# Where the quarters of each weight tile lie in DRAM: one decoder layer on eight cores

## The chip, the cores and the metric

The kernel runs on the 8 cores of one Trainium2 chip. Each core is given its own copy of its inputs in DRAM and runs the same program on its own share of the work; the cores exchange nothing. The metric is the device time, in microseconds, of the slowest core in one execution.

## The reference, cut to what matters

One layer (DEPTH = 1) of a hybrid decoder runs on a sequence of 256 positions with 1024 features, in float32. Index 0 takes the sparse-attention mixer; a SwiGLU channel mixer follows it.

```python
mod = silu(c) @ ada_w + ada_b                       # 1024 x 6144
sh_m, sc_m, g_m, sh_f, sc_f, g_f = split(mod, 6)
h = rms_norm(x, norm_mix_w) * (1 + sc_m) + sh_m
y = nsa_mixer(h, w_in, cmp_pos, cmp_w1, cmp_w2, qk_norm, w_out)
x = x + g_m * y
h = rms_norm(x, norm_ffn_w) * (1 + sc_f) + sh_f
x = x + g_f * ((silu(h @ w_gate) * (h @ w_up)) @ w_down)   # hidden width 2816
```

The mixer projects `h` with `w_in` to queries and three pairs of keys and values, makes compressed keys and values through a small network with weights `cmp_w1`, attends in three branches (compressed, selected blocks, window), weighs the branches with gates, and projects with `w_out`. Every weight is used for a few rows of activations only, and each core reads some 69 MB of weights.

## The kernel before, in words

A core owns 64 query positions (one of four groups) and one half of the 1024 output columns. It needs most of the weights whole, so nearly all of its input is one long stream of weight tiles.

**The stream.** `stream_plan` (line 71) writes out by hand the order of 74 tiles: 63 of 128 partitions x 2048 floats, which is 1 MB and 8 KB for each partition, one of 128 x 384 floats (`gates`), and ten of 128 x 512 floats (`down_end`, 256 KB each, 2 KB for each partition). `STREAM_AT[n]` (line 107) is the running sum of the widths, so tile n begins `P * STREAM_AT[n]` floats into the DRAM tensor `stream`. The host packs that tensor in `lay_out` (lines 1136 to 1139).

**The ring.** In SBUF the tiles go through `ring`, 14 slots of 1 MB (`NSLOT`). The SyncE queue (lines 299 to 321) issues the DMAs in the order of the plan: for tile n it first waits until the tile that held the slot before (n - 14) has been used (semaphores `used`, `mod_used`, `v_used`), for some late tiles also until an earlier tile has landed (`landed_first`, line 99), and then issues one DMA, which adds 16 to the slot's semaphore `slot_in`.

**The layout within a tile.** `QUAD` is 4. Partition p = 4a + b of a tile (a from 0 to 31, b from 0 to 3) lies in quarter b of the tile's megabyte, at row a of that quarter. The four partitions 4a to 4a + 3 thus lie a quarter of a tile apart: 256 KB in a 1 MB tile, 64 KB in a `down_end` tile. The rows 4a + b and 4(a + 1) + b are neighbours in DRAM. The DMA walks a, then b, then the row:

```python
at = P * STREAM_AT[n]
rows = dram["stream"][0, at:at + P * width].rearrange("(b a w) -> a b w", b=QUAD, w=width)
sp.dma_start(ring[:, n % NSLOT, 0:width], rows).then_inc(slot_in[n % NSLOT], 16)
```

**The users.** VectorE multiplies the modulation tiles (`mix`, `ffn_mod`, `gm`, `gf`) by the conditioning vector and sums them, two instructions for each tile (line 561 in `modulate`). TensorE uses the other tiles as the moving operand of float32 matmuls: `project` (line 797) for keys and values, `col_tiles` (line 773) for queries, `w_out`, the SwiGLU rounds (`half_round`) and the down projection (`down`), line 871 for the compression network, line 892 for the gates, and line 1068 for the last two tiles. Each user waits on the slot's semaphore and adds to `used` or its relatives when it has done with a tile. Activations, softmax and small scalings lie on ScalarE, VectorE and GpSimd between these.

**The other transfers.** `x_nat` comes as two halves of 512 KB, from SyncE and ScalarE, `small` as 121 KB from ScalarE, and the result leaves as two DMAs of 64 KB at the end.

Of the kernel before, what the change touches and what calls it, by code (L numbers as in the profile page):

```python
# [24 lines left out]
P = 128  # L25
# [40 lines left out]
def head_of(i, hp, t):  # L66

    return (2 * (i // 2) + hp) * HG + 2 * (i % 2) + t
# [30 lines left out]
def landed_first(n):  # L99

    name, j, _ = PLAN[n]
    if name == "down_end":
        return n - (j + 3 if j < 4 else j + 2 if j < 7 else j + 1 if j == 7 else 7 if j == 8 else 6)
    return n - 3 if name in ("gate2", "up2") or name == "down" and j else None


STREAM_AT = [sum(width for _, _, width in PLAN[:n]) for n in range(len(PLAN) + 1)]
QUAD = 4
# [16 lines left out]
def trunk_kernel(nc, dram):  # L125
    with ExitStack() as ctx:
# [149 lines left out]
        def done(name):  # L276

            return max(at_n for (n, _), at_n in USED_AT.items() if n == name) + 1
# [20 lines left out]
        @block.sync  # L299
        def _(sp):  # L300
            sp.dma_start(x_nat[:, 0, :], dram["x_nat"][0:P, :]).then_inc(x_in[0], 16)
            for n, (name, j, width) in enumerate(PLAN):
                if n >= NSLOT:

                    before = PLAN[n - NSLOT][0:2]
                    if before[0] == "v":
                        sp.wait_ge(v_used, before[1] + 1)
                    elif before[0] in MODS:
                        sp.wait_ge(mod_used, MOD_AT[before] + 1)
                    else:  # L310
                        sp.wait_ge(used, USED_AT[before] + 1)
                if landed_first(n) is not None:

                    m = landed_first(n)
                    sp.wait_ge(slot_in[m % NSLOT], 16 * (m // NSLOT + 1))
                at = P * STREAM_AT[n]
                rows = dram["stream"][0, at:at + P * width].rearrange("(b a w) -> a b w", b=QUAD, w=width)
                sp.dma_start(ring[:, n % NSLOT, 0:width], rows).then_inc(slot_in[n % NSLOT], 16)  # L318
            sp.wait_ge(out_ready, 1)
            sp.dma_start(dram["result"][:, P:2 * P], out_sb[:, P:2 * P]).then_inc(out_done, 16)  # L320
            sp.wait_ge(out_done, 32)
# [756 lines left out]
def lay_out(inputs):  # L1078

    a = {n: np.asarray(w) for n, w in inputs.items()}  # L1080
    ada, ada_b, w_in, w_out = a["ada_w"][0], a["ada_b"][0], a["nsa_w_in"][0], a["nsa_w_out"][0]

    def tiles(w, per):

        k = w.shape[0] // P
        return np.ascontiguousarray(w.reshape(k // per, per, P, -1).transpose(0, 2, 1, 3).reshape(k // per, P, -1))

    def columns(vec):

        return vec.reshape(-1, P).T  # L1090

    heads = [[head_of(i, hp, t) for i in range(NBLK) for hp in range(2)] for t in range(2)]
    q_cols = np.concatenate([np.arange(h * DK, h * DK + DK) for t in range(2) for h in heads[t]])
    gate_cols = np.array([QD + 6 * KV + br * H + h for t in range(2) for br in range(3) for h in heads[t]])
    out_rows = np.concatenate([np.arange(h * DK, h * DK + DK) for pr in range(NP) for i2 in range(2) for t in range(2)
                               for h in (head_of(2 * pr + i2, hp, t) for hp in range(2))])
    f_rows = np.concatenate([np.arange(FT * t + P * b, FT * t + P * b + P) for b in range(NFB) for t in range(2)])
    kv_cols = {"c": (0, 1), "k": (2, 4), "v": (3, 5)}
    kv_cols = {n: np.concatenate([np.arange(QD + KV * j, QD + KV * j + KV) for j in js]) for n, js in kv_cols.items()}
    cw1 = a["nsa_cmp_w1"][0].reshape(2, 2, STRIDE, DK, P).transpose(0, 1, 3, 2, 4).reshape(2, P, STRIDE * P)  # L1100
    cmp_pos = a["nsa_cmp_pos"][0].reshape(2, 2, STRIDE, DK).transpose(1, 3, 0, 2).reshape(P, 2 * STRIDE)
    cmp_w2 = a["nsa_cmp_w2"][0].transpose(1, 0, 2).reshape(P, 2 * DK)
    qk = np.tile(a["nsa_qk_norm"][0].T, (2, 1))
    slopes = np.array([[2.0 ** (-8.0 * (head_of(m // 2, m % 2, t) + 1) / H) for m in range(STEPS)] for t in range(2)], np.float32)

    shared = {"cw1": np.ascontiguousarray(cw1)}
    by_half = []
    for half in range(HALVES):
        own = [512 * half + 256 * t + np.arange(256) for t in range(2)]
        other = [512 * (1 - half) + 256 * t + np.arange(256) for t in range(2)]  # L1110
        order = np.concatenate([own[0], other[0], own[1], other[1]])
        own = np.concatenate(own)
        w_in_rows = w_in[order]
        m = dict(shared)

        mod_cols = {"mix": (D + order, order), "ffn_mod": (4 * D + order, 3 * D + order)}
        mod_cols = {n: np.stack([w.reshape(KD, P) for w in cols], 1).reshape(-1) for n, cols in mod_cols.items()}
        mod_cols.update(gm=2 * D + order, gf=5 * D + own)
        for name, cols in mod_cols.items():
            m[name] = tiles(ada.T[cols], 2)  # L1120
        m["ck"] = tiles(w_in_rows[:, np.concatenate([kv_cols["c"], kv_cols["k"]])], 2)
        m["v"] = tiles(w_in_rows[:, kv_cols["v"]], 4)
        m["q"] = tiles(w_in_rows[:, q_cols], 2)
        m["gates"] = tiles(w_in_rows[:, gate_cols], KD)
        m["w_out"] = tiles(w_out[out_rows][:, order], 2)
        for name, w in (("gate", a["ffn_w_gate"][0][order]), ("up", a["ffn_w_up"][0][order])):
            for r, n in enumerate(ROUNDS):
                n0 = sum(ROUNDS[:r])
                by_k = tiles(np.concatenate([w[:, FT * t + n0:FT * t + n0 + n] for t in range(2)], 1), KD)[0]
                m[f"{name}{r}"] = by_k.reshape(P, -1, SLOT).transpose(1, 0, 2)  # L1130
        down = a["ffn_w_down"][0][f_rows][:, own]
        m["down"], m["down_end"] = tiles(down[0:4 * NDOWN * P], 4), tiles(down[4 * NDOWN * P:], 1)
        m["x_nat"] = np.ascontiguousarray(a["x"][0][:, order])
        m["table"] = [columns(a["c"][0]), columns(a["norm_mix_w"][0][order]), columns(a["norm_ffn_w"][0][order]),
                      *(columns(ada_b[mod_cols[n]]) for n in ("mix", "ffn_mod", "gm", "gf")), qk, cmp_pos, cmp_w2]
        stream = np.empty((1, P * STREAM_AT[-1]), np.float32)
        for n, (name, j, width) in enumerate(PLAN):
            by_place = m[name][j].reshape(P // QUAD, QUAD, width).transpose(1, 0, 2)
            stream[0, P * STREAM_AT[n]:P * (STREAM_AT[n] + width)] = by_place.reshape(-1)
        m = {"stream": stream, **{n: m[n] for n in ("x_nat", "table")}}  # L1140
        by_half.append(m)

    cores = []
    for core in range(CORES):
        group, half = divmod(core, HALVES)
        m = dict(by_half[half])
        positions = np.tile(np.arange(TQ * group, TQ * group + TQ, dtype=np.float32), 2)[:, None]
        first = np.full((P, 1), TQ * group, np.float32)
        m["small"] = np.ascontiguousarray(np.concatenate([positions, first, np.repeat(slopes, TQ, 0)] + m.pop("table"), 1))
        cores.append(m)  # L1150
    return cores
# [19 lines left out]
```

## Time and profile before

| what | value |
|---|---|
| median of 2 runs (lowest to highest) | 225.15 us (223.93 to 226.36) |
| the profiled execution | 224.22 us |
| its span on the slowest core (core 7) | 222.5 us |
| spans of the eight cores | 219.5 to 222.5 us |
| TensorE busy, share of the span | 164.3 us, 74% |
| VectorE busy | 104.7 us, 47% |
| ScalarE busy, GpSimd busy | 38.8 us, 17%; 29.4 us, 13% |
| read from HBM by core 7 | 70.05 MB, 315 GB/s over the span |
| share of the 16 DMA engines, SyncE's queue | 94.3% |

The span runs from the first to the last instruction of the slowest core; the profiled execution took 1.7 us more than that span. Busy shares are of that one core. The share of a DMA queue is the time that its packets took, as a share of the span of 16 DMA engines. A packet here is one contiguous row: 8 KB in the 63 large tiles.

### The profile page before, as it was taken

The page shows a single profiled execution, that of the slowest core. Times are in us where ns is not written, and L with a number is a line of the kernel's source. Part 1 is how long each engine was busy: PE and PEld are TensorE (multiplying, and loading weights), DVE is VectorE, ACT ScalarE, POOL GpSimd, SP SyncE. Part 2 cuts the span into 40 slices and gives each one's busy share as a digit, 9 for nine tenths or more (in the row PEclk, how much of TensorE's full clock was granted, in tenths as well). Part 3 has the DMA queues.
Part 4 walks back from the last instruction along what each step waited for, and adds up shares of the span by engine and source line. Part 5 has one row for each costly group of instructions (what it writes and reads, how often), then busy time and mean ns, then how long its engine had stood idle before and what let it go on. Part 6 is the DMA issues. An engine that isn't in the chain of part 4 may idle for free.

```text
span 222.5 us, 2040 instructions; the slowest of 8 cores (219.5 to 222.5 us)
## 1 busy us (share of the span) xinstructions
PE 164.3 (74%) x725; PEld 74.9 (34%) x725; DVE 104.7 (47%) x231; ACT 38.8 (17%) x99; POOL 29.4 (13%) x53
## 2 busy tenths in 40 slices
PE   0578599999999469696756974996587646757764
PEld 0224244444434168353234332331222112222413
DVE  0391948194797959359998973005601010000003
ACT  2411000000060103164888013010002000010000
POOL 7092000019905020000000000000000000000000
PEclk9999799999999969659699995799799999999997
DMA  6999999999999999999999999999999999999971
GB/s 193 269 290 342 318 330 340 351 321 342 336 348 343 291 347 348 311 351 346 323 346 330 334 342 340 343 336 334 346 346 342 315 305 333 320 306 323 297 237 32
DMA packets 11387, 70.33 MB, mean 316 GB/s; under 512 B 1264, under 2 KB 1776, under 8 KB 3312
## 3 DMA queue, kind: packets, MB, share of 16 engines
q1 hardware_dynamic: 10944, 69.47, 94.3%
q10 hardware_dynamic: 432, 0.71, 1.1%
q8 instruction: 6, 0.10, 0.2%
q14 instruction: 5, 0.04, 0.1%
HBM read 70.05 MB, written 0.13 MB: 315 GB/s over the span
## 4 chain that ended last, share of the span: by engine, by line
DMA 45%; PE 37%; DVE 10%; ACT 4%; issue 1%; SPq 1%; POOL 0%; DVEq 0%
DMA ring<-stream 45%; PE bank L797 17%; PE bank L773 11%; DVE ring L561 5%; PE bank L914 3%; ACT prob L459 1%; DVE prob L675 1%; SPq L318 1%; ACT prob L452 1%; ACT pt L465 1%; PE bank L937 1%; PE bank L1068 1%; PE bank L925 1%; PE bank L962 1%; PE bank L791 1%
## 5 line engine op out<-in xcount | busy, mean ns | idle before, releaser
L561 DVE CUSTOM_DVE_ANT_0 ring<-ring,c_all,small 128x1024 f32<-128x1024 f32 x44 | 55.4, 1297 | 32.4 <-DMA ring<-stream 32.2
L773 PE MATMUL bank<-ring,h2T 128*64 128x512 f32 (+1 forms) x192 | 43.3, 594 | 13.3 <-DMA ring<-stream 12.7
L797 PE MATMUL bank<-ring,hT 128*128 128x512 f32 x96 | 43.8, 609 | 0.0
L773 PEld LDWEIGHTS bank<-ring,h2T 128*64 128x64 f32 x192 | 13.6, 144 | 40.6 <-DMA ring<-stream 20.5
L797 PEld LDWEIGHTS bank<-ring,hT 128*128 128x128 f32 x96 | 18.4, 198 | 20.4 <-issue 20.4
L362 POOL TENSOR_TENSOR root<-var,minus_half 128x2 f32<-128x2 f32 (+4 forms) x5 | 6.4, 1277 | 74.6 <-DVE var L723 44.2
L773 PE MATMUL bank<-ring,actT 128*64 128x256 f32 x80 | 11.1, 407 | 4.4 <-DMA ring<-stream 3.1
L914 PE MATMUL bank<-kT,qz 128*128 128x512 f32 x16 | 12.5, 905 | 0.9 <-DVE negmax L675 0.9
L740 DVE SCALAR_TENSOR_TENSOR sg<-th,bank 128x512 f32<-128x512 f32 (+1 forms) x3 | 1.9, 640 | 22.6 <-ACT th L511 22.6
L382 POOL TENSOR_SCALAR bias<-dist,small 128x256 f32<-128x256 f32 x8 | 8.4, 1049 | 30.8 <-PE bank L791 30.8
L745 DVE SCALAR_TENSOR_TENSOR act_f<-sg,bank 128x512 f32<-128x512 f32 (+1 forms) x3 | 1.9, 643 | 20.4 <-PE bank L773 20.4
L392 POOL TENSOR_TENSOR out_sb<-out_sb,mixed 128x128 f32<-128x128 f32 x1 | 0.5, 452 | 83.8 <-DVE mixed L755 83.8
L511 ACT ACTIVATE th<-bank 128x512 f32<-128x512 f32 (+1 forms) x3 | 1.7, 562 | 53.7 <-PE bank L773 53.7
L416 ACT ACTIVATE kcv<-bank 128x1024 f32<-128x1024 f32 x2 | 1.9, 1023 | 45.9 <-PE bank L797 45.9
L452 ACT ACTIVATE prob<-prob,negmax 128x256 f32<-128x256 f32 x16 | 8.0, 499 | 10.8 <-DVE negmax L675 10.8
L780 PE MATMUL bank<-c_diag,ones 128*128 128x512 f32 x4 | 3.6, 1066 | 8.3 <-DVE c_diag L542 8.3
L773 PEld LDWEIGHTS bank<-ring,actT 128*64 128x64 f32 x80 | 5.2, 139 | 10.0 <-DMA ring<-stream 6.6
L773 PE MATMUL bank<-ring,hT 128*64 128x512 f32 x32 | 7.7, 605 | 1.1 <-DMA ring<-stream 1.1
L871 PE MATMUL bank<-ring,blocks 128*64 128x128 f32 x64 | 5.4, 346 | 4.2 <-DMA ring<-stream 4.2
L615 DVE TENSOR_TENSOR blocks<-bank,small 64x512 f32<-64x512 f32 (+1 forms) x8 | 7.8, 980 | 0.7 <-PE bank L847 0.6
L925 PE MATMUL bank<-ident,prob 128*128 128x128 f32 x32 | 5.4, 295 | 3.5 <-ACT pt L465 3.5
L675 DVE CUSTOM_DVE_ANT_0 prob<-bank,bias 128x256 f32<-128x256 f32 x16 | 6.2, 423 | 3.5 <-PE bank L914 3.4
(170 smaller groups left out, 160.8 us busy)
## 6 DMA issues: line engine op xcount, KB each, us to landing
ring<-stream SPq DMA_DIRECT2D x63, 1024.0 KB, 27.9
ring<-stream SPq DMA_DIRECT2D x10, 256.0 KB, 7.5
x_nat<-x_nat SPq DMA_DIRECT2D x1, 512.0 KB, 5.2
x_nat<-x_nat ACTq DMA_DIRECT2D x1, 512.0 KB, 8.4
ring<-stream SPq DMA_DIRECT2D x1, 192.0 KB, 28.1
small<-small ACTq DMA_DIRECT2D x1, 121.0 KB, 5.4
result<-out_sb ACTq DMA_DIRECT2D x1, 64.0 KB, 1.6
result<-out_sb SPq DMA_DIRECT2D x1, 64.0 KB, 1.7
```

Source lines behind the costliest of these rows:

```text
L362: g.tensor_tensor(root[0:parts, w], var[0:parts, w], minus_half[0:parts, 0:w.stop - w.start], ALU.pow).then_inc(root_ready, 1)
L382: g.tensor_scalar(bias[:, m, :], dist[:], slope, None, ALU.mult)
L452: s.activation(prob[:, m % 4, br, :], prob[:, m % 4, br, :], ACT.Exp, bias=negmax[:, m, br:br + 1], scale=-1.0, accum_out=den[:, m, br:br ...
L561: ins = v.tensor_tensor_reduce(part, part, c_all[:], 1.0, small[:, bias_at + a:bias_at + a + 1], ALU.mult, ALU.add, out[:, a:a + 1])
L615: last = v.tensor_tensor(dst, src, spread(spread(pos, 1, count), 1, G), ALU.add)
L675: v.tensor_tensor_reduce(prob[:, m % 4, br, :], bank[S_BANK[m % 2]][:, br * SEQ:(br + 1) * SEQ], bias[:, m, :], 1.0, HUGE, ALU.add, ALU.mi ...
L773: ins = t.matmul(out[TQ * ct:TQ * ct + TQ, 0:n], lhs, rhs[:, ct * n:(ct + 1) * n], start=first, stop=last)
L780: t.matmul(bank[half][:, :], ones[:], c_diag[:, 4 * half:4 * half + 4, :].rearrange("p k n -> p (k n)"), start=True, stop=True).then_inc(c ...
L797: last = t.matmul(bank[banks[tt]][:, :], hT[:, k, tt * P:(tt + 1) * P], w, start=(k == 0), stop=(k == KD - 1))
L871: ins = t.matmul(bank[5][TQ * kv:TQ * kv + TQ, 0:P], blocks[:, kv, l, :], w1[kv][:, l * P:(l + 1) * P], start=(l == 0), stop=(l == STRIDE ...
L914: t.matmul(bank[S_BANK[m % 2]][:, :], qz[:, hp, i, :], kT[:, i // 2].rearrange("p b n -> p (b n)"), start=True, stop=True).then_inc(s_read ...
L925: last = t.transpose(bank[PT_BANK[m % 2]][:, to:to + P], prob[:, m % 4, br, kt * P:(kt + 1) * P], ident[:])
```

## The change

The DRAM tensor `stream` had shape (1, 128 x sum of widths) and gets shape (4, 32 x sum of widths). Plane b holds quarter b of every tile, in the order of the stream. A tile's quarter keeps its size and the order of its 32 rows; the four quarters of one tile, which lay 256 KB apart in a 1 MB tile, now lie one plane apart: 32 x 134,528 floats, which is 17,219,584 bytes (1051 x 16 KiB). Quarter b of tile n + 1 follows directly on quarter b of tile n. The DMA's pattern has the same three dimensions (32, 4, width) with another step in the middle one. The number of DMAs, their sizes, their order, the partitions and slots to which they go, the waits and all compute are the same.

```diff
-                at = P * STREAM_AT[n]
-                rows = dram["stream"][0, at:at + P * width].rearrange("(b a w) -> a b w", b=QUAD, w=width)
+                at = P // QUAD * STREAM_AT[n]
+                rows = dram["stream"][:, at:at + P // QUAD * width].rearrange("b (a w) -> a b w", w=width)
                 sp.dma_start(ring[:, n % NSLOT, 0:width], rows).then_inc(slot_in[n % NSLOT], 16)
...
-        stream = np.empty((1, P * STREAM_AT[-1]), np.float32)
+        stream = np.empty((QUAD, P // QUAD * STREAM_AT[-1]), np.float32)
         for n, (name, j, width) in enumerate(PLAN):
             by_place = m[name][j].reshape(P // QUAD, QUAD, width).transpose(1, 0, 2)
-            stream[0, P * STREAM_AT[n]:P * (STREAM_AT[n] + width)] = by_place.reshape(-1)
+            stream[:, P // QUAD * STREAM_AT[n]:P // QUAD * (STREAM_AT[n] + width)] = by_place.reshape(QUAD, -1)
```

## Rows read from the trace of the kernel before

**Rows 1.** Page, section 2: DMA share and GB/s in 40 slices, core 7

```profile
DMA  6999999999999999999999999999999999999971
GB/s 193 269 290 342 318 330 340 351 321 342 336 348 343 291 347 348 311 351 346 323 346 330 334 342 340 343 336 334 346 346 342 315 305 333 320 306 323 297 237 32
```

**Rows 2.** Page, section 3: packets in all, and SyncE's queue

```profile
DMA packets 11387, 70.33 MB, mean 316 GB/s; under 512 B 1264, under 2 KB 1776, under 8 KB 3312
...
q1 hardware_dynamic: 10944, 69.47, 94.3%
```

**Rows 3.** Page, section 4: the chain that ended last, by engine

```profile
DMA 45%; PE 37%; DVE 10%; ACT 4%; issue 1%; SPq 1%; POOL 0%; DVEq 0%
```

**Rows 4.** Windows of core 7: stretch, length, engines' busy us, PEclk, DMA share, GB/s

```profile
10.00:60.00 50.00, 45.30 (x121) 20.18 (x120) 29.89 (x54) 2.02 (x5) 17.61 (x24) 0.97 1.00 329
60.00:110.00 50.00, 38.73 (x198) 21.86 (x196) 39.19 (x103) 17.04 (x47) 6.08 (x5) 0.84 0.99 335
110.00:160.00 50.00, 36.73 (x175) 15.92 (x176) 29.73 (x63) 13.83 (x38) 0.55 (x1) 0.91 1.00 340
160.00:185.00 25.00, 17.81 (x82) 5.63 (x80) 1.37 (x2) 1.45 (x3) 0.00 (x0) 0.96 0.98 328
185.00:207.00 22.00, 14.55 (x90) 5.75 (x87) 1.11 (x2) 1.58 (x3) 0.00 (x0) 1.00 1.00 318
```

**Rows 5.** Core 7, chain in order of time: start, us, what

```profile
148.80 34.61 DMA ring<-stream
183.47 9.15 DMA ring<-stream
192.69 9.53 DMA ring<-stream
...
207.89 8.22 DMA ring<-stream
...
216.15 1.80 PE bank L773 x8
```

**Rows 6.** The SyncE DMA line 318: duration of an issue, and time to landing

```profile
L318 SPq DMA_DIRECT2D ring<-stream x74: 534/687/4448, 1.2 to 212.5; - x74
...
DMA to landing us min/median/max: 5.6/26.0/36.4
```

**Rows 7.** What SyncE's queue waited for: us in total, times, longest

```profile
SPq L315 <- DMA ring<-stream: 50.7, 12, 27.0
SPq L318 <- PE bank L797: 34.0, 4, 11.9
```

**Rows 8.** The same windows of two other cores: core 2, then core 4

```profile
110.00:160.00 50.00, 41.60 (x173) 17.06 (x172) 29.46 (x64) 13.89 (x38) 0.55 (x1) 0.80 1.00 341
...
110.00:160.00 50.00, 39.79 (x164) 16.53 (x164) 34.55 (x86) 18.36 (x51) 0.55 (x1) 0.77 1.00 336
```

**Rows 9.** Windows of 10 us: core 7 twice, then core 6

```profile
20.00:30.00 10.00, 7.69 (x17) 3.43 (x16) 6.41 (x12) 0.00 (x0) 0.00 (x0) 0.83 0.97 320
...
80.00:90.00 10.00, 9.49 (x99) 8.77 (x99) 6.09 (x14) 2.44 (x7) 1.64 (x1) 0.83 1.02 346
...
20.00:30.00 10.00, 7.93 (x17) 3.31 (x16) 6.41 (x12) 0.00 (x0) 0.00 (x0) 0.84 1.00 306
```

**Rows 10.** Page, section 5: two groups that wait for the stream

```profile
L561 DVE CUSTOM_DVE_ANT_0 ring<-ring,c_all,small 128x1024 f32<-128x1024 f32 x44 | 55.4, 1297 | 32.4 <-DMA ring<-stream 32.2
L773 PE MATMUL bank<-ring,h2T 128*64 128x512 f32 (+1 forms) x192 | 43.3, 594 | 13.3 <-DMA ring<-stream 12.7
```

**Rows 11.** Core 7, window in which TensorE computes keys and values

```profile
26.00:65.00 39.00, 39.00 (x99) 17.56 (x100) 24.92 (x50) 1.80 (x2) 11.79 (x16) 0.96 1.00 334
```

**Rows 12.** Spans and clocks: fastest core, slowest core

```profile
core 5: 219.5 us, clock 0.837
...
core 7: 222.5 us, clock 0.923
```

## The prediction, made before the changed kernel was run

> **What bounds the kernel now.** I began with the slices of the profile's page, because the change touches only transfers. From the second slice to the third from last the 16 DMA engines are nine tenths busy or more [rows 1], and SyncE's queue alone accounts for 94.3% of their time [rows 2]. No engine comes near that: TensorE is busy for 74% of the span. The chain of waits gives the DMA only 45% and TensorE 37% [rows 3], which looks like a shared bound. The windows correct that reading. From 10 to 160 us the DMA share is 0.99 to 1.00 in each stretch of 50 us, at 329, 335 and 340 GB/s [rows 4], also from 26 to 65 us, where TensorE is busy for all 39.00 of 39.00 us and the chain therefore runs through TensorE [rows 11]. A ring of 14 slots lets both be full at once. Total bytes divided by the rate set the end; TensorE's stretches fit inside.
>
> The tail confirms it. From 148.80 us on the chain is made of four long DMA pieces, and the last tile lands at about 216.15 us; 6.35 us of matmuls, VectorE work and the store end the span of 222.5 us [rows 5, 12]. The two users of the stream that cost most show idle time ahead of them that ended with a landing: 32.2 us on VectorE and 12.7 us on TensorE [rows 10].
>
> Is the queue ever short of work because SyncE issues late? It waits often, 34.0 us for slots that line 797 still uses and 50.7 us in its waits for earlier landings [rows 7]. But a tile takes 26.0 us in the median from issue to landing [rows 6]. At 335 GB/s that is 8.7 MB, so eight or nine tiles stand queued, and a late issue starves nobody.
>
> **The change part by part.** The sum starts from the profiled execution, 224.2 us, of which 222.5 us are span. The median of the runs shown is 225.15 us, 0.9 us above it, which is less than the 2.4 us between the two runs.
>
> *Issues on SyncE.* There are 74 DMAs before and after. Each has three dimensions before and after, of the same counts. One issue takes 687 ns in the median, 74 of them 51 us [rows 6], spread over a span that has more than 200 us of transfers and covered by the 26.0 us of queue. Even if another step cost each issue 0.5 us more, SyncE would issue a megabyte in 1.2 us, and moving one takes 3.1 us at 335 GB/s. Without that cover it would lie on the path for the last tiles, whose quickest landing takes 5.6 us [rows 6]; 10 tiles of 256 KB at 0.5 us would be 5 us at the very most. I take 0.
>
> *Packets.* A partition's row stays contiguous, so 63 tiles give 63 x 128 = 8064 packets of 8 KB, and the page has 11387 - 3312 = 8075 packets of 8 KB or more [rows 2]. The ten small tiles keep rows of 2 KB. Cost 0.
>
> *Slots, waits and compute.* SBUF addresses, semaphores and matmuls are untouched: 0, as long as the tiles land in the same order, which the one queue and the same split over the engines keep.
>
> *The rate at which DRAM serves the rows.* This is the one term that can differ, and no row shows DRAM with planes. The stream takes from 1.2 us (first issue) to 216.15 us [rows 5, 6], 214.9 us, and it is never idle, so 1% of rate is worth 2.1 us and nothing hides it. I bound it with the extremes of the trace around the mean of the three long windows, (329 + 335 + 340) / 3 = 334.7 GB/s [rows 4].
> - From above: the best 10 us that core 7 shows run at 346 GB/s [rows 9]. If the whole stream did, it would save 214.9 x (1 - 334.7/346) = 7.0 us: 217.2 us.
> - From below: the worst 10 us with rows of 8 KB alone are on core 6, 306 GB/s [rows 9]. The whole stream at that rate would cost 214.9 x (334.7/306 - 1) = 20.2 us: 244.4 us.
>
> I take 0, the middle windows. The reason is how little the rate answers to addresses now. The tiles move through 69 MB of DRAM, each of the eight cores reads its own copy, the two halves of the columns are different streams, and in the same 50 us all eight lie between 341 and 336 GB/s, of which the ends are shown [rows 8]. A limit that came from an unlucky placement of quarters should not be so even; a limit of total throughput should. Within a quarter nothing moves: the neighbouring rows that the engines read side by side stay neighbours. What grows is a jump of 256 KB, already far longer than the 8 KB that one packet reads. Sum: 224.2 + 0 + 0 + 0 + 0 = 224.2 us; I forecast 224.7 us, halfway to the median.
>
> How much could a better layout gain at all? The rows say 346 GB/s against 334.7, as above. The Trainium skill (HBM Reference, Specifications) gives a pair of cores 716 GB/s, so about 358 for each when both stream; by that, as an estimate, the gain ends at 214.9 x (1 - 334.7/358) = 14.0 us, 210 us. No window of 10 us that I read reaches that share, so the sum goes by the rows.
>
> **The rivals.**
>
> *A: the spacing of 256 KB costs something now, and planes remove it (faster).* Mechanism: rows that follow each other on a DMA engine lie exactly 2^18 bytes apart, and if DRAM spreads addresses by low bits these queue at the same place. The new spacing, 1051 x 16 KiB, is an odd multiple and breaks that up. For it: the rate swings between 306 and 346 GB/s in windows with the same kind of packet [rows 9], so there is something to remove. Against it: the long windows are even across cores [rows 8]. Price: at most the bound above, 7.0 us, so 217 us; the 26.0 us queue [rows 6] lets slots keep up with a stream ahead by 7 us. The Trainium skill (DMA: Bandwidth & Descriptors, Latency and other measured facts) states that copies whose rows are spaced by large powers of two slow down, 207 GB/s at 512 KiB against 214 in the good case, and 103 at 4 MiB, and that 4 KiB of padding restores the rate. By that rule the planes, 16 MiB plus 432 KiB, are well padded and safe; if its smallest loss, 3%, held at 256 KiB too, this rival would be true at about 7 us, as an estimate. No row here shows a second spacing to test it by.
>
> *B: four distant places cost more than one (slower).* Mechanism: now a tile's rows come from one megabyte, and successive tiles from the next; with planes each DMA engine goes round four regions 17 MB apart, while another core reads its own four. If DRAM has to open a new row for each where it found neighbours open, packets take longer, all through the stream. For it: core 7 itself has full-row stretches at 320 GB/s [rows 9], so packets do slow down at times with the share still at 0.97. Against it: rows of one engine already jump 256 KB, and no stretch in the middle stays low. Price: the whole stream at 320 GB/s costs 214.9 x (334.7/320 - 1) = 9.9 us, 234 us; at 306 it is the 244 us above. It decides the sign beyond 2% once the rate falls under 334.7/1.021 = 328 GB/s.
>
> *C: the stream quickens but TensorE gives it back.* In the stretch from 26 to 65 us TensorE has no idle time left [rows 11], so a quicker stream only fills the ring there and SyncE's 34.0 us of slot waits [rows 7] grow. After 148.80 us, the DMA ends everything and a lead carried over would show. This would leave about half of A, 3 to 4 us: 221 us, within 2%.
>
> That the change does not do what it says has little room: the pattern's middle step is the edit. The hardware may make it invisible, by spreading addresses finely; this is my forecast, not a rival.
>
> **How the numbers follow.** Two per cent, 4.5 us, is about what a measurement of this kernel can tell from no change. No visible effect or rival C: 0.74 (C 0.06 of it). Rival B: 0.16. Rival A beyond 2%: 0.10. The forecast's own range is 222.5 to 227, the spread of the runs and a fraction of a per cent of rate either way. For 8 in 10 I reach down to 220, which takes in C and a weak A and leaves out some 0.08, and up to 231.5, which takes in a weak B (324.5 GB/s: 214.9 x (334.7/324.5 - 1) = 6.8 us) and leaves out 0.10.
>
> **What the changed profile would show.** The forecast: GB/s of 329 to 340 in the three long windows, DMA share 0.99 or more, 74 issues near 687 ns, 8 KB packets unchanged in number, last landing near 216 us. Rival A: the same share with 343 GB/s or more and the four DMA pieces after 148.80 us shorter. Rival B: the share still 1.00 with under 328 GB/s, and more idle time of lines 561 and 773 that ends with a landing. C: higher rate up to 65 us, longer slot waits, the same end. I am wrong about the bound itself if the rate moves by several per cent and the end does not, and wrong about the issues if the small tiles at the end land later while the middle keeps its rate.

## The result, and the profile after

The changed kernel takes 222.5 us in the median (221.33 to 224.27, 40 runs), the kernel before 224.05 us (222.43 to 226.5, 39 runs). The ratio is 0.9933, 95% interval 0.9917 to 0.995. Ratios and intervals are formed from all the fast runs of both kernels and not from the two medians, so they can differ from the quotient of the medians by a few tenths of a per cent. The forecast was 224.7 us with a range of 220 to 231.5 and no change beyond 2% as the likeliest case. That came out. But the interval excludes 1, so there is a gain of 0.7%, about 1.5 us, for which the sum had no term.

The profiled execution took 223.18 us; its slowest core is core 3. First its page: section 2's last two lines (DMA share and GB/s in 40 slices), then the packet line and SyncE's queue of section 3, then section 4's shares of the chain by engine.

```profile
DMA  6999999999999999999999999999999999999991
GB/s 135 269 324 323 342 324 340 324 332 335 340 317 349 329 343 327 336 332 339 335 340 340 326 348 332 324 345 330 327 342 339 349 308 329 309 329 327 320 298 50
DMA packets 11387, 70.33 MB, mean 318 GB/s; under 512 B 1264, under 2 KB 1776, under 8 KB 3312
...
q1 hardware_dynamic: 10944, 69.47, 94.1%
...
DMA 58%; PE 24%; DVE 6%; ACT 4%; SPq 4%; issue 1%; POOL 1%; DVEq 0%
```

The engines are as full as before [rows 1], the packets are the same in number and size [rows 2]. The chain now gives DMA 58% where it gave 45% [rows 3], but it is another core's chain, and the cores differ by more than that within one execution: before, DMA had 41% on core 0 and 59% on core 2. Nothing is read from it.

The same windows of 50 us as before [rows 4], on core 3 (stretch, length, busy us of PE, PEld, DVE, ACT and POOL, granted clock, DMA share, GB/s):

```profile
10.00:60.00 50.00, 46.13 (x123) 20.37 (x124) 30.14 (x57) 2.36 (x5) 18.62 (x24) 1.00 0.98 330
60.00:110.00 50.00, 38.32 (x196) 21.93 (x194) 38.05 (x98) 16.81 (x46) 5.71 (x5) 0.83 1.00 335
110.00:160.00 50.00, 36.76 (x173) 15.85 (x172) 29.45 (x65) 14.29 (x39) 0.55 (x1) 0.90 1.00 335
160.00:185.00 25.00, 17.59 (x71) 4.87 (x72) 1.94 (x3) 1.45 (x3) 0.00 (x0) 0.93 0.97 332
185.00:207.00 22.00, 14.81 (x89) 6.14 (x91) 1.11 (x2) 1.21 (x3) 0.00 (x0) 1.00 0.98 326
```

The three long windows give 330, 335 and 335 GB/s, against 329, 335 and 340. Over all eight cores the mean of these windows is 334.4 GB/s, before 334.9. The bulk of the stream did not get faster.

SyncE's side, from the waits of its queue and the answer for the DMA line 318, is unchanged too [rows 6, 7]:

```profile
SPq L315 <- DMA ring<-stream: 50.2, 12, 27.6
SPq L318 <- PE bank L797: 32.9, 4, 11.9
...
L318 SPq DMA_DIRECT2D ring<-stream x74: 534/634/6014, 1.2 to 212.5; - x74
...
DMA to landing us min/median/max: 5.1/26.0/36.3
```

The chain in order of time ends as before, with four DMA pieces and a last landing at 215.70 us instead of 216.15 [rows 5]:

```profile
149.75 35.08 DMA ring<-stream
...
184.90 9.10 DMA ring<-stream
...
194.06 9.32 DMA ring<-stream
...
208.24 7.41 DMA ring<-stream
...
215.70 1.30 PE bank L773 x8
```

One window does differ. The `gates` tile, whose rows are 1.5 KB, passes between 70 and 80 us. The kernel before, its slowest and its fastest core in that window (cores 7 and 5):

```profile
70.00:80.00 10.00, 4.91 (x26) 1.62 (x25) 9.33 (x12) 0.60 (x1) 2.02 (x1) 1.00 0.97 318
...
70.00:80.00 10.00, 10.00 (x45) 3.99 (x46) 7.73 (x13) 2.28 (x5) 2.94 (x1) 0.81 1.00 329
```

And after, again slowest and fastest (cores 0 and 1):

```profile
70.00:80.00 10.00, 5.08 (x30) 2.35 (x28) 8.44 (x11) 0.60 (x1) 1.84 (x2) 0.84 0.98 329
...
70.00:80.00 10.00, 4.77 (x29) 2.03 (x26) 8.53 (x11) 0.60 (x1) 1.80 (x2) 0.93 0.98 342
```

The slowest core after is as fast as the fastest before; the means of the eight cores are 323.4 and 334.5 GB/s. This pointed to the tiles with short rows. The trace records each packet. The mean duration of SyncE's packets by row length, over all eight cores, says the same:

```
mean ns of a packet       8 KB rows   2 KB rows (down_end)   1.5 KB rows (gates)
before                      389.9          106.3                  122.0
after                       389.7          100.7                   81.4
```

An engine moves 1280/16 = 80 rows of 2 KB and 128/16 = 8 rows of 1.5 KB, so these give 80 x 5.6 + 8 x 40.6 = 773 ns, half of the 1.5 us. The means of `gates` rest on 128 rows a core and scatter from run to run: with the quarters of `gates` together as before, 106 to 145 ns; in planes or without quarters, 78 to 98 ns. The two groups do not touch.

### The profile page after: what moved, and what is told of

Same layout as the page of the kernel before. It is cut to its first block, busy times and chain, and to the rows that moved or that the text cites. A ratio compares the mean times of both kernels' runs of the same rounds, so it can differ in the third digit from the quotient of the medians.

```text
span 221.4 us, 2040 instructions; the slowest of 8 cores (219.4 to 221.4 us)
## 1 busy us (share of the span) xinstructions
PE 163.0 (74%) x725; PEld 74.0 (33%) x725; DVE 104.2 (47%) x231; ACT 39.1 (18%) x99; POOL 30.1 (14%) x53
## 4 chain that ended last, share of the span: by engine, by line
DMA 58%; PE 24%; DVE 6%; ACT 4%; SPq 4%; issue 1%; POOL 1%; DVEq 0%
DMA ring<-stream 58%; PE bank L773 10%; SPq L318 4%; PE bank L871 3%; DVE ring L561 3%; PE bank L914 3%; PE bank L937 2%; ACT prob L452 1%; ACT pt L465 1%; ACT prob L459 1%; DVE prob L675 1%; PE bank L892 1%; PE bank L962 1%; PE bank L940 1%; PE bank L993 1%
## 5 line engine op out<-in xcount | busy, mean ns | idle before, releaser
L773 PE MATMUL bank<-ring,h2T 128*64 128x512 f32 (+1 forms) x192 | 44.4, 604 | 12.7 <-DMA ring<-stream 12.1
L797 PE MATMUL bank<-ring,hT 128*128 128x512 f32 x96 | 42.4, 592 | 0.0
L797 PEld LDWEIGHTS bank<-ring,hT 128*128 128x128 f32 x96 | 17.7, 190 | 19.6 <-issue 19.6
L773 PE MATMUL bank<-ring,actT 128*64 128x256 f32 x80 | 10.2, 388 | 3.8 <-DMA ring<-stream 2.0
L914 PE MATMUL bank<-kT,qz 128*128 128x512 f32 x16 | 11.8, 859 | 1.1 <-DVE negmax L675 1.1
L871 PE MATMUL bank<-ring,blocks 128*64 128x128 f32 x64 | 6.4, 392 | 4.8 <-DMA ring<-stream 4.8
L871 PEld LDWEIGHTS bank<-ring,blocks 128*64 128x64 f32 x64 | 6.2, 214 | 5.6 <-DVE blocks L615 5.6
```

The lines of the kernel that those rows point to most:

```text
L773: ins = t.matmul(out[TQ * ct:TQ * ct + TQ, 0:n], lhs, rhs[:, ct * n:(ct + 1) * n], start=first, stop=last)
L797: last = t.matmul(bank[banks[tt]][:, :], hT[:, k, tt * P:(tt + 1) * P], w, start=(k == 0), stop=(k == KD - 1))
L871: ins = t.matmul(bank[5][TQ * kv:TQ * kv + TQ, 0:P], blocks[:, kv, l, :], w1[kv][:, l * P:(l + 1) * P], start=(l == 0), stop=(l == STRIDE ...
L914: t.matmul(bank[S_BANK[m % 2]][:, :], qz[:, hp, i, :], kT[:, i // 2].rearrange("p b n -> p (b n)"), start=True, stop=True).then_inc(s_read ...
```

## The experiments

Theory S says that the gain sits in the 11 tiles with short rows. Theory L puts it in the 63 large tiles, theory N in no part alone. The kernels e_large, e_short, e_pow2 and e_plain ran beside one another on one chip, where the kernel before took 222.98 us.

**Large tiles alone in planes (e_large), and short tiles alone (e_short).** Each tile gets a place and a pitch between its quarters, and the host packs by the same places. Beyond that only the places differ (edit against the changed kernel):

```diff
-                at = P // QUAD * STREAM_AT[n]
-                rows = dram["stream"][:, at:at + P // QUAD * width].rearrange("b (a w) -> a b w", w=width)
+                at, pitch = PLACE[n]
+                quarters = dram["stream"][0, at:at + QUAD * pitch].rearrange("(b m) -> b m", b=QUAD)
+                rows = quarters[:, 0:P // QUAD * width].rearrange("b (a w) -> a b w", w=width)
```

> Only the 63 large tiles (rows of 8 KB) lie in four planes; gates and the ten down_end tiles (rows of 1.5 and 2 KB) keep their quarters together, as before, in a region behind. Theory S (the change's 0.7% sits in the tiles with short rows, whose packets took 106 ns before and 101 ns after): ratio to the kernel before 1.000, within 0.3%. Theory L (the large tiles' planes give it, by evener rates): ratio 0.993. Theory N (no single part; a scatter of placements): anywhere between 0.99 and 1.01 without order.

Measured: 222.86 us, ratio 1.0006, interval 0.9973 to 1.0038.

> The converse: only the 11 tiles with short rows lie in planes, the 63 large ones keep their megabyte. Theory S: ratio 0.993, and rows of 2 KB near 101 ns in the mean. Theory L: 1.000. Theory N: no order.

Measured: 222.17 us, ratio 0.9942, interval 0.9911 to 0.9974, with rows of 2 KB at 101.1 ns in the mean (104.7 in e_large). The window of `gates`, on the slowest core of e_large and then of e_short (core 1 in both):

```profile
70.00:80.00 10.00, 5.01 (x28) 1.93 (x28) 8.90 (x11) 0.60 (x1) 2.25 (x1) 0.90 0.98 313
```

```profile
70.00:80.00 10.00, 5.07 (x27) 1.82 (x27) 8.88 (x11) 0.60 (x1) 2.57 (x1) 0.91 0.99 330
```

313 against 330 GB/s, and over eight cores 317.9 against 332.5. Theory S holds, theory L falls: planes for the 63 large tiles, 96% of the stream's bytes, change nothing that can be measured, and planes for the 11 others give nearly the whole of the change. Theory N asks for no order, and the two came out in that of S. Both kernels move the short tiles to a region of their own, so that move is not what gains.

**Planes exactly 16 MiB apart (e_pow2).** The large planes get a pitch of 2^22 floats (the first two arguments put large and short tiles in planes):

```diff
+PLACE = places(True, True, large_pitch=1 << 22)
```

> All tiles in planes, but the planes of the large tiles lie exactly 16 MiB apart (short tiles in planes of their own behind). My forecast's reason (the spacing of quarters is invisible to the rate): ratio 0.993, as the change itself. Rival A's mechanism, in the form in which the Trainium skill's page DMA: Bandwidth & Descriptors (Latency and other measured facts) states it for large powers of two: slower, by the page's 103 against 214 GB/s up to a doubling of the time; from rows alone, at least the 306 GB/s bound, 244 us (ratio 1.09).

Measured: 226.14 us, ratio 1.0134, interval 1.0099 to 1.0169. Neither expectation met: not 0.993, and far from 1.09 or a doubling. Its windows on core 2, the slowest core of that run, and below them those of e_short on its slowest core, which ran beside it with the large tiles as before:

```profile
10.00:60.00 50.00, 45.30 (x117) 19.65 (x116) 29.74 (x53) 2.41 (x5) 16.75 (x22) 0.97 1.01 327
60.00:110.00 50.00, 38.98 (x202) 22.64 (x200) 38.17 (x96) 15.84 (x43) 6.97 (x7) 0.82 1.00 329
110.00:160.00 50.00, 36.39 (x171) 15.05 (x170) 29.22 (x66) 15.02 (x43) 0.55 (x1) 0.91 0.99 333
```

```profile
10.00:60.00 50.00, 46.19 (x119) 20.05 (x118) 29.59 (x53) 1.95 (x5) 17.04 (x23) 0.97 1.00 334
60.00:110.00 50.00, 39.05 (x200) 22.77 (x199) 38.71 (x99) 16.44 (x45) 6.51 (x6) 0.82 0.99 336
110.00:160.00 50.00, 37.57 (x173) 15.73 (x172) 29.56 (x68) 14.53 (x41) 0.55 (x1) 0.91 1.00 337
```

The DMA share is full and the rate lower: over all cores and the three windows 330.5 GB/s, against 337.0 in e_short and 335.3 in e_large, with 8 KB packets at 396.6 ns instead of 388.2 and 387.2. The short rows kept their gain (101.4 ns), so the ratio of 1.0134 is net of it: against e_short the loss is 1.0134/0.9942, 1.9%, about 4.3 us. The rate of the large tiles does answer to addresses: planes 1008 x 16 KiB apart cost nothing in e_large, planes 1024 x 16 KiB apart cost this.

**The same with 16 KiB more (e_pad), and the changed kernel beside it (after_again).**

```diff
-PLACE = places(True, True, large_pitch=1 << 22)
+PLACE = places(True, True, large_pitch=(1 << 22) + (1 << 12))
```

> As e_pow2 (ratio 1.013), but the planes of the large tiles lie 16 MiB + 16 KiB apart. If the exact power of two cost e_pow2 its 2%: back to the change's ratio, 0.993. If the loss came from something else in that layout (short tiles in a place of their own): 1.013 again.

> The changed kernel itself, beside e_pad on the same chip: 0.993 if its small gain is a property of the layout; 1.000 if it was of that chip or hour.

Measured, on another chip than e_pow2, where the kernel before took 219.79 us: e_pad 220.71 us, ratio 1.0023, interval 0.9996 to 1.005; after_again 219.18 us, 0.9972, interval 0.9945 to 0.9998. Its three long windows on core 6, e_pad's slowest:

```profile
10.00:60.00 50.00, 45.35 (x121) 20.10 (x120) 29.54 (x55) 1.26 (x3) 16.85 (x24) 0.97 0.99 335
60.00:110.00 50.00, 39.05 (x196) 22.04 (x194) 39.04 (x101) 17.76 (x49) 5.12 (x3) 0.81 1.00 332
110.00:160.00 50.00, 41.68 (x181) 17.52 (x180) 29.10 (x63) 13.21 (x37) 0.55 (x1) 0.82 0.99 337
```

The padding took the ratio from 1.0134 to 1.0023, intervals apart. It did not bring it down to the expected 0.993, nor quite to the changed kernel on the same chip (long windows at 338.0 GB/s in e_pad, 340.8 in after_again). That chip also gives the changed kernel a smaller gain, 0.3% instead of 0.7%; after_again lies between its two expectations, 0.993 and 1.000, and meets neither. The layouts with 16 MiB and with 16 MiB + 16 KiB were never on one chip, so I compare each with its neighbours: e_pow2 is 1.9% behind e_short, e_pad 0.5% behind after_again. So far as these can be compared, 16 KiB of padding removes the larger part of the loss; how much is left is not settled. The Trainium skill (DMA: Bandwidth & Descriptors, Latency and other measured facts) states that spacings by large powers of two slow copies and that a few KiB of padding restore the rate. The direction agrees here. The size does not: the Trainium skill has 103 against 214 GB/s at 4 MiB, and four places 16 MiB apart cost this stream 1.9% of its rate.

**No quarters at all (e_plain).** The edit against the changed kernel:

```diff
-                rows = dram["stream"][:, at:at + P // QUAD * width].rearrange("b (a w) -> a b w", w=width)
+                rows = dram["stream"][0, at:at + P * width].rearrange("(p w) -> p w", w=width)
```

(`at` is that of the kernel before, and the host packs each tile in its order of partitions.)

> No quarters at all: partition p lies at row p of its tile, so a DMA engine's four neighbouring partitions are neighbours in DRAM. If the rate is blind to placement altogether: ratio 1.00 within 0.3%. If what counts is that engines working side by side read neighbouring rows: slower, toward the 306 to 320 GB/s bound, ratio 1.04 to 1.09.

Measured: 222.51 us, ratio 0.9967, interval 0.9937 to 0.9997. That is at the edge of the 0.3% around 1.00, and far from 1.04. Its 8 KB packets took 390.2 ns (387.2 in e_large, 388.2 in e_short), those of 2 KB 99.1 ns. Which rows lie side by side costs the large tiles nothing like the 4 to 9% of the second expectation; a loss of some tenths of a per cent is not excluded. The short rows gain without any planes. So planes are not what makes short rows quick: rows of a small tile were slow with its quarters 64 KiB apart, and quick without quarters.

**The short tiles, amplified.** To see 0.6% better, SyncE loads the ten small tiles five times more ahead of the stream:

```diff
+            for i in range(50):
+                at, pitch = PLACE[TILE_AT["down_end", i % 10]]
...
+                sp.dma_start(ring[:, i // 4, i % 4 * 512:(i % 4 + 1) * 512], rows).then_inc(extra_in, 16)
+            sp.wait_ge(extra_in, 16 * 50)
```

> Amplifier: ahead of the stream SyncE loads the ten down_end tiles five times more (50 DMAs of 256 KB, 6400 rows of 2 KB, into ring space that the stream later overwrites; nothing reads them), then waits for all of them; the layout of all tiles is that of before. Worked out from rows of 2 KB at 106 ns in the kernel before: 6400 x 106/16 = 42.5 us of extra transfers, about 308 GB/s.

> The same 50 extra loads, with the short tiles in planes 688 KiB apart (large tiles as before). Theory S (short rows go quicker in planes, 101 ns): 40.3 us of extra transfers, with the 0.6% of the part alone some 3.5 us less than a_local. If the 0.6% came from something else than the rows' own speed (where the short tiles sit in the tail, waits): both differ by 1.4 us, as without the extra loads.

> The same extra loads; quarters of a short tile lie exactly 256 KiB apart, tiles 1 MiB apart (large tiles as before). Theory D (quarters only 64 KB apart crowd one place, any greater distance is good): like a_planes. Theory A (spacing by a power of two is what costs): like a_local.

> The same extra loads; quarters of a short tile lie 80 KiB apart instead of 64 KiB. Theory D (closeness): like a_local, within half of the difference. Theory A (power of two): like a_planes.

> Amplifier (50 extra loads of short tiles, as a_local) with the quarters of a short tile 256 KiB apart, as in a_256k, but four short tiles share one megabyte, so that quarter b of the next tile follows directly on this one's, as in planes. Theory D (quarters 64 or 80 KiB apart crowd; 256 KiB is enough, and a_256k lost its lead by the gaps between its tiles): like a_planes, 269 us, and over 300 GB/s in the first 40 us. If 256 KiB is not far enough: like a_256k, 273 us.

> Amplifier with short tiles that have no quarters at all (partition p at row p; large tiles as before). If the cost lies in an engine's four neighbouring rows being 64 KiB apart within one tile: like a_planes, 269 us, although the tile is as compact as in a_local. If compactness itself costs: like a_local, 275 us.

Measured (the last two on the chip where the kernel before took 219.79 us, the others where it took 223.16 us):

```
layout of the short tiles            label      us       more than before   ratio, interval
quarters 64 KiB apart (as before)    a_local    274.95   51.8               1.2299 (1.2244 to 1.2354)
quarters 80 KiB apart                a_80k      273.58   50.4               1.2252 (1.2189 to 1.2316)
256 KiB apart, tiles 1 MiB apart     a_256k     272.90   49.7               1.2214 (1.2162 to 1.2267)
256 KiB apart, four tiles in 1 MiB   a_group    269.57   49.8               1.2263 (1.2214 to 1.2311)
planes, 688 KiB apart                a_planes   269.25   46.1               1.2060 (1.2018 to 1.2101)
no quarters                          a_plain    265.53   45.7               1.2092 (1.2045 to 1.2140)
```

From 20 to 40 us these kernels do nothing but load short rows (busy columns at zero, but for 0.45 us of ScalarE in a_plain). The window on the slowest core of a_local, a_80k, a_planes and a_plain, in this order:

```profile
20.00:40.00 20.00, 0.00 (x0) 0.00 (x0) 0.00 (x0) 0.00 (x0) 0.00 (x0) 0.54 0.98 282
```

```profile
20.00:40.00 20.00, 0.00 (x0) 0.00 (x0) 0.00 (x0) 0.00 (x0) 0.00 (x0) 0.50 0.99 277
```

```profile
20.00:40.00 20.00, 0.00 (x0) 0.00 (x0) 0.00 (x0) 0.00 (x0) 0.00 (x0) 0.53 0.97 304
```

```profile
20.00:40.00 20.00, 0.00 (x0) 0.00 (x0) 0.00 (x0) 0.45 (x2) 0.00 (x0) 0.57 1.00 304
```

Planes save 5.7 us against a_local, more than the 3.5 expected. A part of it can be placed. SyncE issues the first tile of the stream once the last extra load has landed. Durations and issue times of the stream's 74 DMAs, on the slowest core of a_local and then of a_planes:

```profile
L355 SPq DMA_DIRECT2D ring<-stream x74: 534/596/8207, 55.0 to 265.6; - x74
```

```profile
L355 SPq DMA_DIRECT2D ring<-stream x74: 534/606/8264, 51.6 to 259.1; - x74
```

In the mean of the eight cores the stream starts at 53.7 us in a_local and at 51.5 in a_planes. These 2.1 us are about what rows of 106 and 101 ns give for the extra loads (42.5 - 40.3 = 2.2 us): the gain belongs to the rows themselves and not only to their place in the tail. The other 3.6 us arise behind the extra loads, and their cause was not shown. The absolute times were set too low: 51.8 us of extra time, not 42.5, since the rate stayed under 308 GB/s and the last of the loads must land before the stream starts.

Theory A falls for short rows: 80 KiB, no power of two, is about as slow as 64 KiB, and its stream starts no earlier (55.3 us). The quarters of `gates` say the same in the kernel before: they lie 48 KiB apart, no power of two either, and its rows gained most. Compactness falls as well: a_plain keeps a tile within the same 256 KB as a_local. It costs no more than planes do on the other chip, and on its own chip it is 4.0 us quicker than a_group.

Theory D, that 256 KiB is far enough, did not hold: both layouts with 256 KiB cost 49.7 and 49.8 us, like a_80k, and their streams start at 53.6 and 53.9 us, as late as that of a_local. (The 269.57 us of a_group look like the 269 expected by theory D only because its chip is the faster.) The window from 20 to 40 us alone would mislead here: over eight cores a_256k reaches 307 GB/s in it, against 304 for a_planes and 289 for a_local, but ahead of it only 277 against 296; a_group lies at 297 in it. What it is in DRAM that makes quarters at 64 to 256 KiB slower than neighbouring rows or than planes at 688 KiB is open. The large tiles with their 256 KiB do not show it.

## Why the prediction came out, point by point

*The start of the sum* was a little high. The forecast of 224.7 us leaned on a median of two runs; over 39 runs the kernel before takes 224.05. Of the 2.2 us between forecast and result 0.65 us are this, and 1.55 the gain.

*The bound* was right. The stream sets the end at full DMA share, and e_pow2 shows it from the other side: against e_short on the same chip its rate is 1.9% lower, its 8 KB packets are 2.2% longer, and its ratio is up by 1.9%, from 0.9942 to 1.0134. Nothing hid that.

*Issues on SyncE* at 0 was right: 634 ns in the median instead of 687, still 74 of them, with the same 26.0 us of queue.

*Packets* at 0 is the step that missed. "The ten small tiles keep rows of 2 KB" counts rows and takes their duration as given, and the `gates` tile is not in that sentence at all. Rows of 2 KB went from 106 to 101 ns and those of 1.5 KB from 122 to 81 ns. With e_short at 0.9942 this term is worth 0.6% of 223 us, 1.3 us with an interval of 0.6 to 2.0, instead of 0. The packets' own means account for 0.8 us, which lies within that interval; whether there is a rest, and where, was not shown. A hint was there: the 14th slice, in which a good part of `gates` passes, is the lowest between the fourth and the 37th at 291 GB/s [rows 1], and the prediction did not ask why; after, `gates` passes in slices of 329 and 343. For the small tiles at the end no window shows it: from 185 to 207 us the eight cores' means are 322 before, 325 after, 326 for e_large and 323 for e_short, in no order.

*The rate* at 0 was right for the large tiles: 334.9 and 334.4 GB/s in the long windows, and 1.0006 for e_large. The reason given was too strong. The even rates of the cores [rows 8] do not show that the rate is blind to addresses: all cores have the same layout, so a cost that comes with the layout is even as well. In e_pow2 the 8 KB packets are longer on every core, 393 to 400 ns against 387 to 390 in e_short.

*Rival A* (a power-of-two spacing costs now, planes remove it) had the right sign for a wrong reason. For large tiles 256 KiB costs nothing (e_large); for short ones quarters do cost, but at 48 and 80 KiB as well as at 64. Its price of 7 us fell with it. *Rival B* (four distant places cost more) falls with e_large as well: its large planes lie 1008 x 16 KiB apart, the change's 1051 x 16 KiB, and neither costs anything. A cost of that sign exists at exactly 16 MiB: 1.9% of 223 us against e_short, 4.3 us, under half of the 9.9 us that I gave it. *Rival C* did not occur: there was no quicker stream in the middle, and slot waits for line 797 went from 34.0 to 32.9 us.

So "within 2%" came out because the part of the stream that could have moved the time by several per cent did not answer, and a part with a twenty-fifth of its bytes gave 0.6%.

## What to carry to other kernels

When a change touches how a stream lies in DRAM, split the stream by row length and read each class from its own window before costing it: rows of 2 KB and less answered to the layout here, rows of 8 KB only to a spacing of exactly 16 MiB. Even rates across cores that share one layout say nothing about whether the layout costs. Do not place the planes of a stream exactly 16 MiB apart if some KiB of padding are free; not every power of two costs, as 256 KiB within a tile cost rows of 8 KB nothing. And do not cut a small tile into quarters without a reason: the plain order was as quick as planes. Compare packets and rates of runs on one chip: the changed kernel itself had 8 KB packets of 389.7 ns in one trace and of 384.0 ns where the kernel before took 219.79 us, 5.7 ns apart with no change at all, where e_pow2 lies 8.4 ns above e_short.

## What the runs showed of the hardware that was not expected

- Rows of 2 KB, loaded by all eight cores with nothing else going on, ran at 289 GB/s (mean of eight cores, 20 to 40 us) with quarters 64 KiB apart, 304 in planes 688 KiB apart and 313 with no quarters, the last on a chip that is some 1.5% faster.
- Four planes exactly 16 MiB apart lengthen 8 KB packets from 388.2 (e_short, same chip) to 396.6 ns; 16 KiB more between the planes, on another chip, took the ratio from 1.0134 to 1.0023.
- With eight cores streaming, the long windows stayed near one level, with means over the eight cores of 334.4 to 340.8 GB/s in every layout but e_pow2 (330.5). The Trainium skill (HBM Reference, Specifications) gives about 358 GB/s for each core of a pair. The runs stay below it: the largest of these means is 340.8 GB/s (after_again).
- Between two chips the unchanged kernel differs by 1.5% (223.16 and 219.79 us), more than the effect under study; times are therefore set against those of the kernel before on the same chip.
